# Three elementwise products move from GpSimd to VectorE, some waits move by a step, and the output leaves in two stores instead of four

### What does this kernel compute?

```python
h = _rmsnorm(x, norm_g[l])
proj = jnp.einsum('bsd,de->bse', h, w_in[l])
ua, va, ga, q, k, v, gb, xc, gc = jnp.split(proj, pts, axis=-1)
ya = _spatial_gating(ua, va, a_ln_g[l], a_ln_b[l], a_w_s[l], a_b_s[l])   # gelu, LayerNorm(va)*g+b, mix over positions
yb = _swa_sink_attention(q, k, v, b_sinks[l], rel_bias)
yc = _multiscale_pool(xc, c_w_pool[l], c_scale[l])                        # map w_pool, times c_scale
mix = jnp.concatenate([ya * jax.nn.silu(ga), yb * jax.nn.silu(gb), yc * jax.nn.silu(gc)], axis=-1)
x = x + jnp.einsum('bse,ed->bsd', mix, w_out[l])
...
return _rmsnorm(x, final_g)
```

### Which lines change?

The product of `w_pool_sb` with `c_scale` and the two on `va` (LayerNorm's gain and offset) go from GpSimd to VectorE, at J = 27 and 33. `mix_heads` goes from J = 33 and 35 to 35 and 36. `mix_high` and `mix_low` are run one J later. `sum_xc` comes one J earlier. A four-column Exp is run on ScalarE at J = 10. The output leaves in two stores of half the columns; of each half ScalarE scales the first quarter and VectorE the second.

```diff
+AT_WARM_EXP = 10
-AT_MIX_B = (33, 35)
+AT_MIX_B = (35, 36)
+AT_MAP_SCALE = 27
...
-            for c, done, count in ((2, y_dve, 1), (0, y_act, 1), (3, y_dve, 2), (1, y_act, 2)):
-                sp.wait_ge(done, count)
-                sp.dma_start(out[:, G * c:G * c + G], y[:, c, :]).then_inc(y_stored, 16)
-            sp.wait_ge(y_stored, 16 * 4)
+            for half in range(2):
+                sp.wait_ge(y_act, half + 1)
+                sp.wait_ge(y_dve, half + 1)
+                sp.dma_start(out[:, 2 * G * half:2 * G * half + 2 * G],
+                             y[:, 2 * half:2 * half + 2, :].rearrange("p c d -> p (c d)")).then_inc(y_stored, 16)
+            sp.wait_ge(y_stored, 16 * 2)
...
-            pool.tensor_tensor(pool_rows, pool_rows, c_scale_sb, ALU.mult).then_inc(map_scaled, 1)
...
-            pool.wait_ge(ln_shifted, 1)
-            settle(pool.tensor_tensor(va[:], va[:], ln_g_sb, ALU.mult))
-            pool.tensor_tensor(va[:], va[:], ln_b_sb, ALU.add).then_inc(ln_done, 1)
-            pool.wait_ge(ln_done, 1)
...
+                if J == AT_WARM_EXP:
+                    sc.activation(warm[:], ones[:, 0:4], ACT.Exp).then_inc(act_warm, 1)
...
-                    if J == AT_MIX_TURN[i]:
+                    if J == AT_MIX_TURN[i] + 1:
                         mix_high(i)
...
-            sc.wait_ge(y_weighed, 2)
-            for c in range(2):
+            for c in (0, 2):
+                sc.wait_ge(y_weighed, c + 1)
                 sc.activation(y[:, c, :], y[:, c, :], ACT.Copy, scale=rstd_y[:]).then_inc(y_act, 1)
...
+            def layer_scale():
+                ve.wait_ge(ln_shifted, 1)
+                ve.wait_ge(broadcast_done, 1)
+                settle(ve.tensor_tensor(va[:], va[:], ln_g_sb, ALU.mult))
+                ve.tensor_tensor(va[:], va[:], ln_b_sb, ALU.add).then_inc(ln_done, 1)
+
+            def scale_map():
+                ve.wait_ge(late_loaded, 16)
+                ve.wait_ge(broadcast_done, 1)
+                pool_rows = w_pool_sb.rearrange("p g d -> p (g d)")
+                ve.tensor_tensor(pool_rows, pool_rows, c_scale_sb, ALU.mult).then_inc(map_scaled, 1)
...
-                if J == last_step("xc") + 2:
+                if J == last_step("xc") + 1:
                     sum_xc()
...
+                if J == AT_LN + 3:
+                    layer_scale()
+                if J == AT_MAP_SCALE:
+                    scale_map()
...
-                    if J == AT_MIX_TURN[i]:
+                    if J == AT_MIX_TURN[i] + 1:
                         mix_low(i)
...
-            ve.wait_ge(y_weighed, 3)
-            ve.tensor_scalar(y[:, 2, :], y[:, 2, :], rstd_y[:], None, ALU.mult).then_inc(y_dve, 1)
+            ve.wait_ge(y_weighed, 2)
+            ve.tensor_scalar(y[:, 1, :], y[:, 1, :], rstd_y[:], None, ALU.mult).then_inc(y_dve, 1)
```

More of the change, by code:

```diff
@@ L353, in _ @@
             pool.wait_ge(consts_set, 4)
-            pool_rows = w_pool_sb.rearrange("p g d -> p (g d)")
-            pool.tensor_tensor(pool_rows, pool_rows, c_scale_sb, ALU.mult).then_inc(map_scaled, 1)
-            pool.wait_ge(map_scaled, 1)
             pool.wait_ge(scores_read, PIECES)
```

### What did one profiled run look like?

The page is one execution under the profiler, slowest core; times in us unless marked ns, Lnnn a source line. Parts: engine busy times, 40 slices in busy tenths (PEclk is TensorE's granted clock), DMA queues, the critical chain, the costliest instruction groups (busy, mean ns, idle before and its releaser), DMA issues.

```text
span 208.3 us, 2771 instructions; the slowest of 8 cores (205.8 to 208.3 us)
## 1 busy us (share of the span) xinstructions
PE 190.6 (91%) x1038; PEld 160.3 (77%) x1038; DVE 171.9 (83%) x165; ACT 153.3 (74%) x186; POOL 27.6 (13%) x25
## 2 busy tenths in 40 slices
PE   8879999899699899999899999997999799999940
PEld 7879999898488687768687878765888688888830
DVE  0668889997599699699999878599999979699930
ACT  3679976665589676979797999967765795777550
POOL 1000203000493000004001000550400000000020
PEclk9999999999999999999999999999999999999996
DMA  6999999999999999999999999999999999995007
GB/s 124 278 346 339 328 311 341 321 284 236 335 340 330 348 341 340 346 335 337 359 337 340 329 346 302 329 327 335 351 329 315 330 341 324 333 333 200 9 0 201
DMA packets 13567, 62.64 MB, mean 301 GB/s; under 512 B 1729, under 2 KB 2033, under 8 KB 9073
## 3 DMA queue, kind: packets, MB, share of 16 engines
q1 hardware_dynamic: 13264, 62.40, 91.9%
q10 hardware_dynamic: 194, 0.05, 0.1%
q0 software_dynamic: 96, 0.02, 0.0%
HBM read 61.40 MB, written 1.06 MB: 300 GB/s over the span
## 4 chain that ended last, share of the span: by engine, by line
DMA 30%; DVE 22%; PE 18%; ACT 14%; issue 8%; SPq 5%; ACTq 0%; DVEq 0%
DMA w_raw<-w_dram 30%; DVE w_lo L601 15%; ACT w_hi L390 8%; PE quad L854 6%; PE quad L859 6%; PE quad L855 6%; SPq L269 3%; ACT logits L434 1%; DVE mix_b L711 1%; DVE x_square L607 1%; SPq L263 1%; ACT L480 1%; ACT L461 1%; ACT L434 1%; DVE mix_lo L727 1%
## 5 line engine op out<-in xcount | busy, mean ns | idle before, releaser
L601 DVE TENSOR_TENSOR w_lo<-w_raw,w_hi 128x1024 fp32r<-128x1024 f32 (+2 forms) x81 | 136.1, 1706 | 21.0 <-ACT w_hi L390 20.6
L390 ACT ACTIVATE w_hi<-w_raw 128x1024 fp32r<-128x1024 f32 (+2 forms) x81 | 111.3, 1386 | 36.3 <-DMA w_raw<-w_dram 35.6
L854 PE MATMUL rest<-w_hi,x_split 128*128 128x512 f32 x128 | 51.2, 400 | 0.3 <-ACT w_hi L390 0.3
L855 PE MATMUL rest<-w_hi,x_split 128*128 128x512 f32 x128 | 50.0, 391 | 0.0
L859 PE MATMUL rest<-w_lo,x_split 128*128 128x512 f32 x128 | 36.3, 395 | 2.1 <-DVE w_lo L601 2.1
L859 PEld LDWEIGHTS rest<-w_lo,x_split 128*128 128x128 f32 x128 | 23.6, 188 | 9.0 <-DVE w_lo L601 4.2
L854 PEld LDWEIGHTS rest<-w_hi,x_split 128*128 128x128 f32 x128 | 24.0, 188 | 6.0 <-ACT w_hi L390 0.7
L855 PEld LDWEIGHTS rest<-w_hi,x_split 128*128 128x128 f32 x128 | 24.1, 188 | 4.7
L854 PE MATMUL quad<-w_hi,mix_hi 128*128 128x512 f32 x64 | 25.2, 394 | 0.0
L855 PE MATMUL quad<-w_hi,mix_lo 128*128 128x512 f32 x64 | 24.9, 389 | 0.0
L859 PE MATMUL quad<-w_lo,mix_hi 128*128 128x512 f32 x64 | 18.3, 390 | 0.0
(11 more groups left out here) (135 smaller groups left out, 162.8 us busy)
## 6 DMA issues: line engine op xcount, KB each, us to landing
w_raw<-w_dram SPq DMA_DIRECT2D x35, 1024.0 KB, 13.6
w_raw<-w_dram SPq DMA_DIRECT2D x38, 512.0 KB, 16.8
w_raw<-w_dram SPq DMA_DIRECT2D x8, 256.0 KB, 9.2
x_raw<-x_t_dram SPq DMA_DIRECT2D x3, 384.0 KB, 9.5
out_dram<-y SPq DMA_DIRECT2D x4, 256.0 KB, 3.9
bias_raw<-rel_table SPq DMA_DIRECT2D x2, 256.0 KB, 18.6
maps_sb<-maps_dram SPq DMA_DIRECT2D x1, 512.0 KB, 15.6
x_raw<-x_t_dram SPq DMA_DIRECT2D x2, 192.0 KB, 4.7
```

The source lines that it names most:

```text
L390: sc.activation(w_hi[n % SPLIT_SLOTS][:, at], w_raw[n % RAW_SLOTS][:, at], ACT.Copy).then_inc(hi_done, 1)
L601: ve.tensor_tensor(w_lo[n % SPLIT_SLOTS][:, at], w_raw[n % RAW_SLOTS][:, at], w_hi[n % SPLIT_SLOTS][:, at].bitcast(F32), ALU.subtract).the ...
L854: pe.matmul(bank, high(kt), hi, start=kt == 0 and not begun, stop=False)
L855: pe.matmul(bank, low(kt), hi, start=False, stop=False)
```

### How fast was the old version?

| | before |
|---|---|
| time, median of 3 runs | 211.66 us (211.66 to 212.55) |
| the profiled execution's own time | 210.11 us |
| its span, slowest core (core 2) | 208.3 us |
| spans of the 8 cores | 205.8 to 208.3 us |
| busy PE, DVE, ACT, POOL | 190.6, 171.9, 153.3, 27.6 us |
| DMA | 62.64 MB, mean 301 GB/s |
| from 140 to 160 us: DVE busy, DMA share, GB/s | 19.94 us, 1.00, 333 |
| the two products on `va`, POOL | 2.69 and 3.22 us, from 132.48 us |
| the product on `w_pool_sb`, POOL | 1.44 us, from 97.67 us |
| the last matmul's start | 200.10 us |
| final scaling: ACT two quarters, DVE two quarters | 1.34 us; 0.49 and 0.75 us, all from 201.89 us |

### What did the forecast say?

The weight stream bounds the kernel up to about 160 us, TensorE from mix_c on. 0.7 us net from the earlier mix_c plus 0.2 us from the tail made 0.9 us: 210.7 us predicted, range 209.0 to 212.4 us.

### Did it help?

Slower: a run takes 1.1% more time than it did.

The changed kernel takes 214.22 us (median of 4, 213.78 to 214.96) against 211.94 us for the kernel before (median of 4). The ratio is 1.0107, with a 95% interval of 1.0069 to 1.0146: slower by 1.1%, outside the predicted range. The two profiled executions differ by more than the medians do (214.33 us, and 210.11 us for before). Every core is longer: 208.2 to 212.5 us, where before had 205.8 to 208.3 us. Part of that belongs to the two executions alone: the split of step 7, which nothing of the change precedes on VectorE, already ends 0.7 us later (median of the cores). By the split of step 19 it is 1.4 us, in the medians of the cores 84.8 against 83.4 us, and the kernel with all of the change but the shift of mix_high and mix_low stands at 83.5 us there.

What follows compares the result with a forecast made beforehand.

Steps and rivals of the forecast that it cites:

- The stream of weights sets the pace up to about 160 us: Up to about 160 us, work saved on other engines mostly returns as waiting for data; ScalarE waits 6.7 us, 136-168 us.
- The price of the later mix_low: At step 44: mix_lo of the third quarter, behind one more split of 2.25 us, comes later; 0.5 us lost.
- mix_c 1.5 us earlier, of which TensorE uses 1.2 us: VectorE's chain before TensorE's transposes shortens, so mix_c comes about 1.5 us earlier and TensorE's 1.2 us wait goes.
- the 1.97 us of the forecast: GpSimd's broadcast of final_g beside two VectorE splits: 6.46 us against 4.49 us undisturbed, so 1.97 us cost.
- The tail: Output stores at the end: two of four issues end some 0.4 us earlier, the megabyte still moves; 0.2 us gained.
- The early Exp and sum_xc: Both lie under the weight stream, so they change nothing.
- The slower case: mix_lo behind the split delays step 44 by 2.25 us, mix_c no earlier: near 213.0 us; chance of slower 0.16.

### Why was the prediction wrong?

The main cause of the measured outcome, 214.22 us against 211.94 us (ratio 1.0107, 1.0069 to 1.0146), is that mix_high and mix_low were run one step later (the shift below). That one edit, made alone in the kernel before, gave a ratio of 1.019 (1.014 to 1.024); the whole change without it gave 0.9962 (0.9938 to 0.9987). So in the changed kernel the shift costs 1.0107 less 0.9962, 1.45% or 3.1 us, and everything else together gives 0.4% back. (The two ratios are from two sets of runs, each against the kernel before in its own set.)

How it costs: VectorE takes its work in program order. One step later, mix_low of the first two quarters stands behind the split of step 40 and the gate, and that of the last two behind the split of step 45. TensorE's step 44 reads the second of them, and its pooling map after step 39 writes into the memory from which mix_low reads the first. So both wait: in the profile of the changed kernel 0.6 to 1.6 us at the map on every core and 1.0 to 1.6 us at step 44 on six, where the kernel before waited at neither. On the slowest core those splits waited for their own weights first (0.88 and 1.68 us), so TensorE there waits at step 44 for the landing of weights that step 44 does not use. From here on it has no other wait, so what it loses reaches the end.

Point by point:

- The stream of weights sets the pace up to about 160 us, and the moved products cost nothing there. The outcome is right: the products moved alone, with mix_heads later, gave 0.9994 (0.9973 to 1.0015). But the later mix_heads, to which the prediction gave no price, makes TensorE wait 0.9 us or more for mix_b on every core, and the map starts 0.6 us later; what made up for that by step 43 was the earlier mix_c.
- The price of the later mix_low, forecast as 0.5 us at step 44. This is the step that failed, twice. The term was mis-sized: the prediction let mix_lo come "about when step 43 has ended", taking 2.25 us for the split in front of it and nothing for that split's own wait for weights. By its own numbers it was too small already. It had mix_lo done at 166.7 us and step 43 ended near 167.3 us; with mix_lo 2.25 us later and VectorE 1.5 us earlier, against TensorE 1.2 us earlier, step 44 waits some 1.4 us and the sum gains next to nothing. With only the last two quarters late, step 44 waited 0.6 to 2.1 us on the four cores read. And one waiter was missing: the pooling map waits until mix_low has read the second quarter. In the kernel before, mix_lo of the first two quarters ended 2.1 us before the map on seven cores and 0.15 us before it on the slowest, where a split beside GpSimd's broadcast had taken 4.26 us; with everything but the shift changed it is 2.6 us on all eight. Against that the shift moves it by 3.2 us (a split and the gate), which leaves the 0.6 us that four cores waited in the changed kernel; on the slowest core the split's own wait of 0.88 us for its weights comes on top. With only the first two quarters late, the map waited up to 1.2 us and the ratio was 1.0028 (1.0001 to 1.0055), 0.66% above that with no quarter late.
- mix_c 1.5 us earlier, of which TensorE uses 1.2 us. Half right: with the products moved alone, which takes GpSimd's broadcast out of the stretch, mix_c is done 1.55 us earlier on the slowest core of the kernel before and 0.9 us in the mean of the cores, and TensorE waits for it nowhere. The broadcast had cost VectorE the 1.97 us of the forecast on the slowest core alone: on six others the split beside it took 3.06 us instead of 2.28 us, on core 7 3.99 us. But the wait of 1.2 us was the slowest core's, and only core 7 had one like it (1.0 us); on the other six mix_c held TensorE up by less than 0.3 us. And step 43 starts at 162.9 us in the mean of the cores, the same as before, as the wait for mix_b had used the gain up.
- The tail, forecast as 0.2 us. Right in kind, too small: the two stores alone gave 0.9959 (0.9932 to 0.9986), 0.9 us. The queue of SyncE is busy with them for 0.96 us instead of 1.82 us, and the last landing is waited for 3.2 us instead of 3.7 us.
- The early Exp and sum_xc, forecast as nothing. Not tried alone; all but the shift (0.9962) is no further than the intervals from the stores (0.9959) and the products (0.9994) together, so they leave nothing that these runs could show.
- The slower case was named, mix_lo behind the split holding up step 44 by its full 2.25 us, at 213.0 us (211.66 plus 2.25 less 0.2 is 213.7). Its mechanism came true with two waits instead of one, 1.6 us each on the slowest core, and the kernel took 214.2 us.

The move of the products does help in one way: in the kernel with the shift alone, GpSimd's broadcast still lies beside these splits, and the map waits 3.1 us on six cores instead of 0.6 to 1.6 us. That fits the shift alone costing 1.9% and the shift within the change 1.45%, but the intervals do not separate the two. How the cost in the changed kernel divides between the two pairs is open: the first has about 1.4 us from ratios, the second the rest, 1.7 us (1.0107 less 1.0028), with intervals nearly as wide as either. The spans of single cores point to the second: with it alone late, cores 0 and 2 took 2.6 and 1.7 us more than in the kernel before, and with the first alone late 0.5 us each; but the former comes from three executions and one die.

### What carries over to other kernels?

Moving a small piece of work one slot later in an in-order engine does not cost the slot's own work alone: it also inherits whatever the instruction put in front of it waits for, here a weight load. Before such a move, list every waiter of the semaphore that the work signals, those too that only reuse the memory it reads, and take the slack of each from the trace (the end of the work, the start of the waiter), on every core: here 2.1 us on seven cores and 0.15 us on the slowest, against 3.2 us put in front, would have shown this one. And a wait seen on the slowest core is worth a term of the sum only where the other cores show it too.

### What did the hardware show beside it?

A wait of TensorE can cost more than its length. In the kernel with the shift alone, the six cores that waited 3.1 us had a mean granted clock of 0.50 to 0.85 from 157 to 161 us, part or all of it at the 1.2 GHz level, and the pooling map took 2.05 us on core 0 instead of 1.13 us; cores 1 and 5, which waited 1.1 us, stayed at 1.00. In the changed kernel, waits of 1.6 us left it at 1.00 from 154 to 178 us on the slowest core. With only the last two quarters late, core 0 waited 2.1 us and had 0.53 in the 2 us behind it and 0.61 in the next 2 us, while core 2 waited 1.6 us and stayed at 1.00. The Trainium skill, in "TensorE: Matmul & The Clock Gate", Part 1, has the engine default to 1.2 GHz after idling and return to 2.4 GHz after sustained work; the two levels and the order of events in these traces agree.

GpSimd's broadcast slowed VectorE's splits by 1.96 us on five cores of that kernel and by 1.5 us on a sixth (3.81 us for a split of 2.28), while on cores 1 and 5 three splits, the last of them beside some 2 us of the broadcast, took their undisturbed 6.7 us. On these two the broadcast itself was longest, 4.19 and 4.36 us against 2.47 to 4.09 us on the others; the profile's spans of GpSimd are rough. The Trainium skill, in "GPSIMD Engine Reference", section 8 (Key points), names contention with VectorE instructions that have two SBUF inputs, as these splits do; six cores agree, and two show that an overlap in the trace need not cost anything. What decides it was not tried.
